# The second input projection by Strassen's seven block products

### What does this kernel compute?

```
h_lat = layer_norm(x) * (1.0 + sc_l[:, None, :]) + sh_l[:, None, :]
h_ctx = layer_norm(ctx) * (1.0 + sc_c) + sh_c
q, k, v, o, z, g = jnp.split(h @ w_in, ODD_SPLITS, axis=-1)   # 5 x 1024 columns and 16
y = jax.nn.sigmoid(o) * hsum * jax.nn.silu(z)                 # latent tokens only
```

### What was edited?

The keys, the values and the two halves of the gates are each a product of 256 tokens (a pair of tiles) by 1024 inner by 1024 columns. Each such unit is now cut into 2 x 2 blocks and made of seven block products in place of eight, with sums of blocks on both sides. A block product is 4 x 3 matmuls with 512 moving columns. There are 34 units (9 pairs for keys and for values, 8 for each half of the gates), so 238 block products.

The projection is now two blocks of program. The first makes the norm, the transposed tokens, the gate rows and the queries (32 steps), and writes the three token blocks and four sums of token blocks that the products need to DRAM (`hsum`). The second loads them again, one for each product, rounds them, and adds the products up on ScalarE, VectorE and GpSimd. Weights are held once, in seven slots. The sums of weight blocks are made by GpSimd in the first layer's merge, one group of 128 rows in each of 16 turns, and go through DRAM (`wsum`). The layout of the weights in DRAM (`w1q`, `w1s`) is made on the host as before.

```diff
+class SecondProjection:
+
+
+    WEIGHTS = (("w", 0), ("t", 3), ("t", 0), ("t", 2), ("w", 2), ("t", 1), ("w", 3))
+    ROWS = (0, 4, 3, 2, 1, 5, 6)
+
+    def __init__(self, nc, m, a, s):
+        self.nc, self.a, self.s = nc, a, s
+        self.tokens = [*range(CT, NT), *range(CT)]
+        self.pairs, self.latent = NT // 2, LT // 2
+        self.whi, self.wlo = m.sb("p1_whi", [P, 7, 4, CH], F32R), m.sb("p1_wlo", [P, 7, 4, CH], F32R)
+        self.wst = m.sb("p1_wst", [P, 2, 4, CH])
+        self.w_ld, self.w_hi, self.w_lo = m.sem("p1_w_ld", 2), m.sem("p1_w_hi"), m.sem("p1_w_lo", 2)
+        q = [(None, 2 * kh + c, 3 + 2 * c + kh) for c in range(2) for kh in range(2)]
+        self.stream = q + [(p, i, i) for p in range(4) for i in range(7)]
+        self.units = [(p, pair) for p in range(4) for pair in range(self.pairs if p < 2 else self.latent)]
+        self.first = [min(u for u, (p, _) in enumerate(self.units) if p == x) for x in range(4)]
+
+    def w_load(self, eng, j):
+        p, i, slot = self.stream[j]
+        if j >= 2:
+            eng.wait_ge(self.w_hi, j - 1)
+            self.low_ready(eng, j - 2)
+        if p is None:
+            src = self.a["w1q"][:, i]
+        else:
+            kind, block = self.WEIGHTS[i]
+            src = (self.a["w1s"] if kind == "w" else self.s["wsum"])[4 * p:4 * p + 4, block]
+        eng.dma_start(self.wst[:, j % 2], src.rearrange("k p n -> p k n")).then_inc(self.w_ld[j % 2], 16)
+
...
+def queries_and_sums(nc, m, a, s, keep, w):
+
+    tag, NX, RING, NH, NACC, NST = "pa_", 2, 4, 4, 3, 3
+    TOK, PAIRS, LAT = w.tokens, w.pairs, w.latent
...
+    def slot_free(eng, i):
+        if i >= NH:
+            pair = (i - NH) // 2
+            eng.wait_ge(g_mm, i - NH + 1)
+            eng.wait_ge(sum_done, 4 * pair + 4)
+            eng.wait_ge(row_stored, 32 * pair + 32)
+            if pair < LAT:
+                eng.wait_ge(hi_done, i - NH + 1)
+                eng.wait_ge(lo_done, i - NH + 1)
+
...
+            load_x(0)
+            load_x(1)
+            w.w_load(sp, 1)
+            load_x(2)
+            w.w_load(sp, 2)
+            load_x(3)
+            w.w_load(sp, 3)
+            for pair in range(PAIRS):
+                for i in range(2 * pair + 2, min(2 * pair + 4, NT)):
+                    if i >= 4:
+                        load_x(i)
+                rows(pair)
+                q = pair < LAT
+                if q:
+                    query_out(4 * pair)
+                gate_out(2 * pair)
+                for n in range(2):
+                    sum_out(pair, n)
+                if q:
+                    query_out(4 * pair + 1)
+                    query_out(4 * pair + 2)
+                gate_out(2 * pair + 1)
+                for n in range(2, 4):
+                    sum_out(pair, n)
+                if q:
+                    query_out(4 * pair + 3)
+                if pair in (2, 3, 4, 5, 6):
+                    w.w_load(sp, pair + 2)
...
+            def row_sums(pair):
+                for i in (2 * pair, 2 * pair + 1):
+                    modulated(pool, i)
+                ta, tb = ht[:, 2 * pair % NH], ht[:, (2 * pair + 1) % NH]
+                a11, a12, a21, a22 = ta[:, 0:4], ta[:, 4:KD], tb[:, 0:4], tb[:, 4:KD]
+                terms = ((a21, a22, ALU.add), (sums[:, 0], a11, ALU.subtract), (a11, a21, ALU.subtract), (a12, sums[:, 1], ALU.subtract))
+                for n, (p, q, op) in enumerate(terms):
+                    if pair or n >= 2:
+                        pool.wait_ge(sum_stored[n % 2], 16 * (2 * pair + n // 2))
+                    if n:
+                        pool.wait_ge(sum_done, 4 * pair + n)
+                    G.tensor_tensor(sums[:, n % 2], p, q, op).then_inc(sum_done, 1)
+
...
+            def normalised(i):
+                p = i % 2
+                dve.wait_ge(x_ld[i % NX], 16 * (i // NX) + 16)
+                if i >= 2:
+                    dve.wait_ge(rstd_done, i - 1)
+                for h in range(2):
+                    V.bn_stats(stats[:, p, h, :], x[:, i % NX, h * 512:(h + 1) * 512]).then_inc(stats_done, 1)
+                dve.wait_ge(stats_done, 2 * i + 2)
+                if i >= 2:
+                    dve.wait_ge(xn_done, i - 1)
+                V.bn_aggr(mv[:, p, :], stats[:, p].rearrange("p a b -> p (a b)")).then_inc(var_done, 1)
+                dve.wait_ge(rstd_done, i + 1)
+                V.tensor_scalar(x[:, i % NX, :], x[:, i % NX, :], mv[:, p, 0:1], rstd[:, p, :], ALU.subtract, ALU.mult).then_inc(xn_done, 1)
+
...
+            def query_step(k):
+                pair, step = divmod(k, 4)
+                c, half_c = divmod(step, 2)
+                r = 2 * pair % RING
+                pe.wait_ge(lo_done, 2 * pair + 2)
+                if k >= NACC:
+                    pe.wait_ge(out_done, k - NACC + 1)
+                for j in range(2):
+                    at = (2 * half_c + j) * P
+                    dst = acc[k % NACC][:, 2 * j * P:2 * (j + 1) * P].rearrange("p (a n) -> p a n", a=2)
+                    for i in range(KD):
+                        kh, kt = divmod(i, 4)
+                        slot = 3 + 2 * c + kh
+                        if pair == 0 and half_c == 0 and j == 0 and kt == 0:
+                            w.low_ready(pe, 2 * c + kh)
+                        mm = split_mm(nc, dst, w.whi[:, slot, kt, at:at + P], w.wlo[:, slot, kt, at:at + P],
+                                      h_hi[:, r:r + 2, i, :], h_lo[:, r:r + 2, i, :], i == 0, i == KD - 1)
+                mm.then_inc(mm_done, 1)
+
+            turned(0)
+            turned(1)
+            for pair in range(PAIRS):
+                q = pair < LAT
+                for b in range(2):
+                    if q:
+                        query_step(4 * pair + 2 * b)
+                    if 2 * pair + 2 + b < NT:
+                        turned(2 * pair + 2 + b)
+                    if b and q:
+                        query_step(4 * pair + 3)
+                    gates(2 * pair + b)
+                    if not b and q:
+                        query_step(4 * pair + 1)
+
+
+def seven_products(nc, m, s, keep, w, cols, dec):
+
+    tag, NSTG, RING = "pb_", 4, 4
+    UNITS, FIRST = w.units, w.first
+    NU, N = len(UNITS), 7 * len(UNITS)
+    KINDS = range(4)
+    gated = [p >= 2 for p, _ in UNITS]
+    plain = sum(not g for g in gated)
+    stg = m.sb(tag + "stg", [P, NSTG, 4, P])
+    r_hi, r_lo = m.sb(tag + "r_hi", [P, RING, 4, P], F32R), m.sb(tag + "r_lo", [P, RING, 4, P], F32R)
+    s1, s5, u2, u3, t5 = (m.sb(tag + n, [P, CH]) for n in ("s1", "s5", "u2", "u3", "t5"))
+    out, sg = m.sb(tag + "out", [P, 4, 2, CH]), m.sb(tag + "sg", [P, 4, CH])
+    room = m.sb(tag + "room", [P, 3, D])
+    acc = [m.ps(tag + f"acc{i}") for i in range(4)]
+    tp = [m.ps(tag + f"tp{i}", (P, 2, 512)) for i in range(2)]
+    ld, hi_done, lo_done, mm_done = m.sem(tag + "ld", NSTG), m.sem(tag + "hi"), m.sem(tag + "lo"), m.sem(tag + "mm")
+    s1_done, s5_done, u2_done, u3_done, t5_done = (m.sem(tag + n) for n in ("s1_d", "s5_d", "u2_d", "u3_d", "t5_d"))
+    made, sg_done, z_done, gate_done = (m.sem(tag + n, 4) for n in ("made", "sg_d", "z_d", "gate_d"))
+    stored = [m.sem(tag + f"stored{i}", 4) for i in range(2)]
...
+            for j in range(N):
+                u, i = divmod(j, 7)
+                if j + NSTG + RING < N:
+                    load(j + NSTG + RING)
+                if i == 6:
+                    store(C11, u)
+                elif i < 3 and u:
+                    store((C21, C22, C12)[i], u - 1)
+                p = UNITS[u][0]
+                if p + 1 < 4:
+                    if u == FIRST[p] + 2 and i in (3, 4):
+                        w.w_load(sp, stream_of[p + 1, i - 3])
+                    if last_unit(u) and 1 <= i < 6:
+                        w.w_load(sp, stream_of[p + 1, i + 1])
...
+            for j in range(N):
+                u, i = divmod(j, 7)
+                act.wait_ge(mm_done, j + 1)
+                if i == 0:
+                    if u:
+                        act.wait_ge(made[C11], u)
+                    nc.scalar.activation(s1[:], acc[j % 4][:], ACT.Copy).then_inc(s1_done, 1)
+                elif i == 2:
+                    if u:
+                        act.wait_ge(made[C22], u)
+                    nc.scalar.activation(s5[:], acc[j % 4][:], ACT.Copy).then_inc(s5_done, 1)
+                if j + RING < N:
+                    high(j + RING)
...
+            for j in range(N):
+                u, i = divmod(j, 7)
+                if i == 2:
+                    pool.wait_ge(u2_done, u + 1)
+                    pool.wait_ge(s5_done, u + 1)
+                    if u:
+                        pool.wait_ge(made[C12], u)
+                    G.tensor_tensor(t5[:], u2[:], s5[:], ALU.add).then_inc(t5_done, 1)
+                elif i == 5:
+                    pool.wait_ge(u3_done, u + 1)
+                    slot_free(pool, C22, u)
```

(246 more changed lines are left out.)

214 lines of the change are left out of this document (212 added, 2 removed).

### What does the profiler show before the change?

How to read it: one execution, slowest core, us unless ns; L and a number is a source line. 1 busy time by engine, 2 the same in 40 slices (tenths; PEclk the granted TensorE clock), 3 DMA queues, 4 the chain that set the end, 5 groups by cost and what they waited for, 6 DMA issues and landing times. The chain is left out here.

```text
span 3813.1 us, 51191 instructions
## 1 busy us (share of the span) xinstructions
PE 3534.7 (93%) x17340; PEld 2666.5 (70%) x17340; DVE 2207.0 (58%) x3467; ACT 1283.1 (34%) x2070; POOL 1494.8 (39%) x991
## 2 busy tenths in 40 slices
PE   6999996799999999999769959999999998999798
PEld 4787883456666666666468847888998886887586
DVE  4666644566666666666346655443334443777576
ACT  3422334334444444444320034222223332664300
POOL 1133313456777777677623321100000001444354
PEclk8999997789999999999979979999999999999899
DMA  5234537411111111111155442221211114677563
GB/s 189 95 113 131 141 94 233 132 38 34 34 34 33 39 37 33 34 34 33 44 190 176 138 136 97 78 71 66 73 57 57 47 36 131 207 220 242 210 210 137
DMA packets 313681, 394.25 MB, mean 103 GB/s; under 512 B 81965, under 2 KB 208061, under 8 KB 313361
## 3 DMA queue, kind: packets, MB, share of 16 engines
q1 hardware_dynamic: 281312, 317.34, 27.3%
q10 hardware_dynamic: 21040, 37.43, 3.1%
q0 software_dynamic: 11136, 36.98, 2.4%
HBM read 267.99 MB, written 121.20 MB: 102 GB/s over the span
## 5 line engine op out<-in xcount | busy, mean ns | idle before, releaser
L1403 DVE TENSOR_REDUCE al_mx<-al_sx 128x1 f32<-128x512 f32 (+1 forms) x960 | 562.6, 632 | 267.9 <-PE al_sx L1480 254.7
L235 PE MATMUL pj_acc<-pj_whi,pj_h_hi 128*128 128x512 f32 x1808 | 711.6, 394 | 0.0
L236 PE MATMUL pj_acc<-pj_wlo,pj_h_hi 128*128 128x512 f32 x1808 | 706.0, 390 | 0.0
L237 PE MATMUL pj_acc<-pj_whi,pj_h_lo 128*128 128x512 f32 x1808 | 705.5, 390 | 0.0
L1343 ACT ACTIVATE al_e<-al_st 128x1024 f32<-128x1024 f32 x432 | 443.2, 1027 | 577.5 <-PE al_st L1493 568.0
L845 DVE TENSOR_TENSOR pj_h_lo<-pj_hall,pj_h_hi 128x1024 fp32r<-128x1024 f32 x258 | 377.8, 1465 | 282.4 <-ACT pj_h_hi L713 282.3
L1373 POOL TENSOR_TENSOR al_acc_p<-al_acc_p,al_e 128x1024 f32<-128x1024 f32 x192 | 457.5, 2383 | 20.1 <-POOL al_acc_p L1369 0.4
L787 POOL TENSOR_TENSOR pj_wlo<-pj_wst,pj_whi 128x2048 fp32r<-128x2048 f32 x28 | 129.0, 4606 | 728.0 <-ACT pj_whi L697 728.0
L713 ACT ACTIVATE pj_h_hi<-pj_hall 128x1024 fp32r<-128x1024 f32 x258 | 270.5, 1055 | 415.2 <-PE pj_acc L237 397.4
L1502 PE MATMUL al_acc<-al_e,vres 128*64 128x512 f32 x1728 | 402.5, 601 | 0.0
L235 PEld LDWEIGHTS pj_acc<-pj_whi,pj_h_hi 128*128 128x128 f32 x1808 | 341.5, 189 | 70.1 <-issue 0.6
(11 more groups left out here) (285 smaller groups left out, 5731.8 us busy)
## 6 DMA issues: line engine op xcount, KB each, us to landing
s_proj<-pj_stage SPq DMA_DIRECT2D x162, 256.0 KB, 2.0
pj_wst<-in_w ACTq DMA_DIRECT2D x28, 1024.0 KB, 5.5
ml_k<-s_proj SPq DMA_DIRECT2D x36, 512.0 KB, 4.4
ml_v<-s_proj SPq DMA_DIRECT2D x36, 512.0 KB, 8.6
mo_in<-s_proj SPq DMA_DIRECT2D x34, 512.0 KB, 6.2
hm_w<-in_ada_w SPq DMA_DIRECT2D x16, 1024.0 KB, 8.7
ml_qt<-s_qt SPq DMA_DIRECT2D x32, 512.0 KB, 6.1
s_h<-ml_h POOLq DMA_DIRECT2D x32, 512.0 KB, 8.0
```

Source lines behind the costliest of these rows:

```text
L235: nc.tensor.matmul(out, s_hi, m_hi, start=start, stop=False)
L236: nc.tensor.matmul(out, s_hi, m_lo, start=False, stop=False)
L237: return nc.tensor.matmul(out, s_lo, m_hi, start=False, stop=stop)
L1403: V.tensor_reduce(mx[:, x:x + 1], slots[x % NSX][:, 0:spans[x % NS][1]], AX.X, ALU.max).then_inc(sx_max, 1)
```

### What were the times without the change?

| | us |
|---|---|
| time, median of 3 runs | 3815.93 (3808.82 to 3816.26) |
| the profiled execution's own time | 3814.73 |
| its span in the trace | 3813.1 |
| TensorE busy | 3534.7 (93%) |
| VectorE busy | 2207.0 (58%) |
| ScalarE busy | 1283.1 (34%) |
| GpSimd busy | 1494.8 (39%) |
| first product of the second projection starts at | 2233.0 |

### What was expected?

TensorE was taken to set the time where the change acts. Gains of 110 us against costs of 120 us gave 3826 us, or about 3766 us if GpSimd's subtractions and weight pieces hide behind TensorE; range 3780 to 3870 us.

### Faster or slower?

Slower: a run takes 2.7% more time than it did.

The changed kernel takes 3913.91 us (median of 4 runs, 3912.11 to 3921.65) against 3815.54 us before, a ratio of 1.0266 with a 95% interval of 1.0247 to 1.0284. The forecast was 3826 us, 3780 to 3870. The direction came out as forecast, which is little: it stood at a chance of 0.48 against 0.38 for faster, on costs of 120 us against gains of 110. The loss is ten times the one forecast, and the time lies 44 us above the range.

A forecast was written before the change was run, and what follows sets the result against it.

The forecast's parts named there:

- costs of 120 us against gains of 110: Whole kernel: added work on the path costs 120 us, while matmuls removed and norm moved beside queries gain 110 us.
- The saving, 91 us: Second projection, keys, values and gates: 3264 matmuls become 2856, so 408 fewer at 0.223 us each, 91 us less.
- 19 us credited for the norm beside the queries: First key column: norm, transposes and gate rows move beside 32 query steps, recovering 19 of its 41 us excess.
- The sums in the merge, 28 us: First layer's merge: GpSimd's four subtractions and a store lengthen a turn from 11.7 to 13.5 us, +28 us in 16 turns.
- The new block boundary, 18 us: Between query and product blocks: context pair's sums, stores and first loads add 18 us.
- The later start of 8 us: Start of the projection: two tiles and two weight pieces must be ready, +8 us.
- In the query block the next tile is loaded only behind the last store of a pair: 2 to 3 us a pair, +20 us: Query block: loading the next tile only after a pair's last store costs 2 to 3 us a pair, +20 us.
- The weights held once, 8 us at each of three changes: Product block's weight changes: one staging buffer's pieces finish after the last is wanted, +8 us at each of three changes.
- 43 us against 35: Weight changes: one buffer's four pieces take 43 us, against 13 x 2.68 = 35 us until the last is wanted.
- 14 us for evictions, scans and waits between shorter products: Product block: evictions, scans and waits between the shorter products add 14 us.
- 8 us for weights at the first block: First block's weights: the single holding costs +8 us there too, part of +32 us for weights held once.
- The two terms put at 20 and 24 us: Query block's late tile loads, +20 us, and weights held once, 8 us at each of three changes.

### Why was the prediction wrong?

The main cause of the outcome: the change saves what it should on TensorE, and three pieces of support work ahead of and between the products take back nearly twice that. With the tokens' rows loaded earlier, the weights kept over all column groups and no weight sums in the merge, the kernel took 3742.05 us, 78 us less than the kernel before on the same chip (3819.81); with none of the three edits, 98 us more (3913.91 against 3815.54). Each edit alone took off part of it: the rows earlier 63 us (3850.89), the weights kept 69 us (3844.53), no sums 36 us (3878.24). The last two leave needed work out, so they price it and do not mend it.

The steps that failed are the sizes of two waits, that for the next tile's rows in the query block and that for weights held once; both had the right mechanism, and each cost 70 us.

- **The saving, 91 us: right.** It was 408 matmuls at 0.223 us. The 64 starts that gave 5.36 us a step have 63 intervals, so a step is 5.44 us and a matmul 0.227 us, which makes 92 us. With the weights kept the product block took 660.7 us for 238 products of 12 x 0.227 = 2.72 us, 647 us in all: the products do run back to back.
- **19 us credited for the norm beside the queries: 8 too much, even once the rows come in time.** The norm cost 137 - 18 x 5.44 = 39 us in the first column before. With early rows the query block took 212 us for 32 steps; the 32 query steps before had taken 185 us (2664.7 to 2849.2; a query step is 48 matmuls with 256 moving columns, 5.8 us): 28 us over, 11 less than 39.
- **The sums in the merge, 28 us: right.** The last turn stored 31 us later, and without the sums that was gone. The mechanism, GpSimd's list of 6 us more in a turn of 11.7 us, is the one foreseen, and the turn took the 13.5 us that were summed. There is some luck in that: the sum had 6.3 us for the subtractions, which took 5.2, and nothing for VectorE's own add, which went from 1.2 to 2.2 us.
- **The new block boundary, 18 us: right.** From the last query's eviction at 2543.8 us to the first product at 2560.4 us it is 16.6 us. The later start of 8 us did not come (27.0 us against 29.6 from the merge's last store to the first product).
- **"In the query block the next tile is loaded only behind the last store of a pair: 2 to 3 us a pair, +20 us": the mechanism right, the size three and a half times too small; this is one step that failed.** The trace shows seven waits of 53 us together and the clock at 0.88, for which there was no term; with the rows issued a pair earlier the block fell from 282 to 212 us, 70 us. The 2 to 3 us had no row behind them. The rows landed in 7.2 us (median), as two stores of `hsum` and in five pairs a weight piece go in the same moment: 5.1 us of wait in a pair without the piece, 7.4 to 9.7 with it.
- **The weights held once, 8 us at each of three changes: this is the other step that failed.** The sum of the links of one staging buffer (43 us against 35) took each link to begin when the one before it ended. With the weights kept the product block was 70 us shorter (730.2 to 660.7 us), 23 us a change, waits of 19 to 21 us and clock together: in the gap from 2743 to 2764 us, where TensorE stood still, the granted clock averaged 0.61, and the first ten matmuls after it start 0.43 us apart, the pace of the 1.2 GHz level, against 0.227 us at 2.4 GHz. In the timeline of that gap the links wait in the lists of SyncE, ScalarE, VectorE and GpSimd, behind the products' own work. How much each link costs stays open: loads cut to a quarter, which landed in half the time, gave 17 us and remainders on VectorE alone 9 us; starting VectorE's remainders three products later cost 53 us.
- **14 us for evictions, scans and waits between shorter products, and 8 us for weights at the first block: 22 us, measured 13.** With the weights kept the product block took 660.7 us, 13 over the 647 of its matmuls. TensorE's waits in it were 7 us, 3 of them for the held bank, and all lie before 2630 us, in the first 70 us of the block; from there the evictions cost nothing.

The terms as they came out: gains 92 + 11; costs 31 merge, 17 boundary, 70 rows, 70 weight changes, 13 start of the products, 4 tail, less 3 at the start. That is 202 - 103 = 99 us, against 97 in the spans. The two terms put at 20 and 24 us were 70 each, 96 us too little; the other costs came to 14 us less than forecast and the gains to 7 less, which leaves the miss of 88 us.

The stretched subtraction in the gap (0.69 us alone, 4.57 us beside GpSimd's remainder of 4.50 us) is what the Trainium skill, SBUF — State Buffer, "Who interferes with whom", describes: a VectorE instruction with two SBUF inputs contends with a GpSimd instruction that reads SBUF, and the later one is blocked until the other ends. This trace agrees: GpSimd's remainder ran from 2752.98 to 2757.48 us, and VectorE's subtraction, started at 2753.45, ended at 2758.02.

The Trainium skill, Perfetto Trace Analysis, "DMA Optimizations", says that it may make sense to give one engine the loads and another the stores where there are loops. Here SyncE issues both, in order, and the kernel with the row loads moved shows what the order costs; loads on a queue of their own were not tried.

### What carries over to other kernels?

Saving matmuls moves the limit to whatever prepares their operands: count the links of a preparation chain with the queue each link stands in, and not as a sum of durations. A load that sits behind the last store of a round can cost its full landing time under the traffic of that round, as the rows did here, so read that time from the busiest neighbour in the trace and not from a lone transfer. A gap on TensorE can be paid a second time in clock: here the waits of the query block were 53 us and the block lost 70, with a granted clock of 0.88.

### What did the runs show that I had not expected?

- A VectorE subtraction of 128x512 with both inputs in SBUF took 0.69 us alone and 4.57 us when it started 0.5 us after a GpSimd subtraction of 4.50 us. In the merge VectorE's add of the residual went from 1225 to 2201 ns on the mean beside GpSimd's sums.
- Moving work three products later on an engine that was busy 55% of the stage (403.6 of 730.2 us) cost 53 us, and the work was what frees a staging buffer.
- In the merge the DMA engines moved 293 GB/s at a share of 0.84 against 155 GB/s at 0.46 without the sums, and 1 MB pieces there landed in 11.4 us (median) against 6.6 us for the pieces loaded after the merge.
